# Max sweeps begun among the zb, u and za projections, and half of the merge placed among the last 512 queries' attention

## What was changed

64 sweeps are placed among the zb, u and za tiles, the first 40 of them on one pair of PSUM banks. The za tiles come in the order 3, 0, 1, 2 of their feature slices. The remaining 96 sweeps are spread over the first 24 units. Merge tiles 0 to 15 cover tokens 0 to 1023 and stand among the last 8 units; they use PSUM banks 4 to 7 alone. Tiles 16 to 31 cover the other tokens, after attention. The merge weights are loaded and cast once for each half. In the last 8 units the logarithm is taken once for a pair of heads. The late weight pieces have four staging buffers instead of two.

```diff
-FIRST = 16
-def attention_plan():
+ZORD = (3, 0, 1, 2)
+ONE_BANK = 40
+EARLY = 16
...
+    plan = []
+    group = 0
+    def sweeps(n):
+        nonlocal group
+        for _ in range(n):
+            plan.append(("max",) + groups[group][0:2] + (group,))
+            group += 1
+    for p in range(4):
+        if p == 0:
+            plan += [("zb", 0, 0), ("zb", 0, 1), ("u", 0, 0), ("u", 0, 1)]
+            sweeps(1)
+            for what, tc in (("zb", 2), ("zb", 3), ("u", 2), ("u", 3)):
+                plan.append((what, 0, tc))
+                sweeps(1)
+            sweeps(1)
+            continue
+        for tc in range(NT):
+            plan += [("mix", p - 1, tc), ("zb", p, tc)]
+            sweeps(1)
+        plan.append(("yb", p - 1))
+        for tc in range(NT):
+            plan.append(("u", p, tc))
+            sweeps(2 - tc % 2)
+    for q in range(4):
+        for tc in range(NT):
+            if q == 0:
+                plan.append(("mix", 3, tc))
+            plan.append(("za", q, tc))
+            sweeps(2 if q else 1)
+        if q == 0:
+            plan.append(("yb", 3))
...
-        if group < len(groups) and groups[group][0] < now + NU:
+        if group < len(groups):
             late = swept * all_exps < weighed * all_sweeps or groups[group][0] < now + 2
+        elif tile < len(tiles) and 7 in gated:
+            what, it = tiles[tile]
+            ready = max(gated[7], freed.get((what, it - 1), sweep_end[-1]) + SIGNAL)
+            late = merged * late_exps < late_weighed * all_tiles
+            choice.append((max(ready - pe - 48, 0), 0 if late else 3, "tile"))
...
+        def gates(it):
+            return (rests[it % 2], rests[2 + it % 2]) if it < EARLY else (TA[it % 3], TB[it % 3])
+        def gates_free(it):
+            return it - 1 if it < EARLY else 0 if it < EARLY + 3 else it - 2
+        def merge_of(it):
+            return (it % 16) // 2, 2 * (it // 16) + it % 2
+        def merge_bank(it):
+            return 4 if it < EARLY else 4 * (it % 2)
+        def bank_last(it):
+            return it - 1 if it < EARLY else it - 2
...
-        g_in = [0] * 36
+        g_in = [0] * 60
         def group(i):
-            g_in[i] = piece(w_g[i], 1024, ring(i), 128)
-        for i in range(12 + NRING):
+            g_in[i] = piece(w_g[i if i < 36 else i - 24], 1024, ring(i), 128)
+        def group_of(it, r_):
+            return 12 + 24 * (it // EARLY) + 3 * merge_of(it)[0] + r_
+        for i in range(36 + NRING):
             group(i)
         o_in = []
...
+        NLATE = g_in[36 + NRING + 2] - 1
         def stage(i):
-            return i % NEARLY if i < NE else (i - NE) % 2
+            if i < NE:
+                return i % NEARLY
+            return (i - NE) % 2 if i < NLATE else PLAIN[(i - NLATE) % 4]
...
+        def sweep_bank(n):
+            return 4 if n < ONE_BANK else 4 + 2 * (n % 2)
...
+            for s_ in plan:
+                if s_[0] == "max" and s_[2] == len(unit_groups(UNITS[s_[1]][0])) - 1:
+                    scatter_row(s_[1])
+                g = closes(s_)
+                if g is not None:
+                    load(g_in[g + NRING + 2] - 1)
...
+                elif s_[0] == "b":
+                    add(s_[1])
+                if s_[0] in ("ga", "gb", "b") and closes(s_) is not None:
+                    cast_group(closes(s_) + NRING)
...
             def sweep(u, k_, g):
                 c, h = UNITS[u]
                 i, seg = unit_groups(c)[k_]
-                b = 4 + 2 * (g % 2)
-                if g >= 2:
+                b = sweep_bank(g)
+                if g == 0:
+                    w.wait_ge(v_v1, V_DONE[5])
+                    w.wait_ge(d_kpe, 64)
+                    w.wait_ge(d_rot, 128)
+                elif g <= ONE_BANK:
+                    w.wait_ge(v_max, max_done[g - 1])
+                else:
+                    w.wait_ge(v_mix, 16)
                     w.wait_ge(v_max, max_done[g - 2])
                 for k in range(2):
                     t = 4 * c + 2 * i + k
...
-            w.wait_ge(a_zb, 16)
-            w.wait_ge(a_u, 16)
-            w.wait_ge(v_mix, 16)
-            w.wait_ge(d_kpe, 64)
-            w.wait_ge(d_rot, 128)
-            for p in range(4):
-                w.wait_ge(g_cast, g_in[8 + p])
-                for tc in range(NT):
+            def gate(it):
+                b, last = merge_bank(it), bank_last(it)
+                m, tc = merge_of(it)
+                if it == 0:
+                    w.wait_ge(v_max, max_done[len(max_done) - 1])
+                if it == EARLY:
+                    w.wait_ge(v_o, 32)
+                    w.wait_ge(a_ln, 32)
+                w.wait_ge(g_cast, g_in[group_of(it, 0)])
+                w.wait_ge(a_m, 2 * last + 1)
+                project(ring(group_of(it, 0)), tc, ps[:, b, :]).then_inc(p_ga, 1)
+            def gate_b(it):
+                b, last = merge_bank(it), bank_last(it)
+                m, tc = merge_of(it)
+                w.wait_ge(g_cast, g_in[group_of(it, 1)])
+                w.wait_ge(a_m, 2 * last + 2)
+                project(ring(group_of(it, 1)), tc, ps[:, b + 1, :]).then_inc(p_gb, 1)
+            def product(it):
+                b, last = merge_bank(it), bank_last(it)
+                m, tc = merge_of(it)
+                wab = ring(group_of(it, 2))
+                w.wait_ge(g_cast, g_in[group_of(it, 2)])
+                w.wait_ge(g_ya, 8 * tc + 8)
+                w.wait_ge(v_m, 2 * last + 1)
+                for p in range(4):
+                    i = e.matmul(ps[:, b + 2, :], lhsT=wab[:, p, :], rhs=ya(p, tc), start=p == 0, stop=p == 3)
+                i.then_inc(p_a, 1)
+            def product_b(it):
...
-            w.wait_ge(a_m, 64)
-            w.wait_ge(v_m, 64)
             for t in range(16):
-                w.wait_ge(g_add, 28 + t // 4 + 1)
+                w.wait_ge(a_m, 62 if t < 2 else 64)
+                w.wait_ge(v_m, 62 if t < 2 else 64)
+                w.wait_ge(g_add, (EARLY - 1, EARLY, 31, 32)[t // 4])
...
+            def opened(it, k):
+                m, tc = merge_of(it)
+                if it == 0:
+                    w.wait_ge(g_ya, 16)
+                w.wait_ge(g_add, gates_free(it))
+                w.wait_ge((p_ga, p_gb)[k], it + 1)
+                e.activation(out=gates(it)[k], in_=twos(ps[:, merge_bank(it) + k, :]), func=AF.Tanh,
+                             bias=bmh[:, 16 + 8 * k + m:17 + 8 * k + m], scale=0.5).then_inc(a_m, 1)
...
-                    e.activation(out=L2[pp % 2][orow, :], in_=ps[drow, 2 + u % 2, :], func=AF.Ln).then_inc(a_ln, 1)
+                    e.activation(out=L2[pp % 2][orow, :], in_=ps[drow, 2 + u % 2, :],
+                                 func=AF.Ln if u < 24 else AF.Copy).then_inc(a_ln, 1)
                     if u % 2 == 1:
                         w.wait_ge(a_ln, u + 1)
+                        if u >= 24:
+                            e.activation(out=L2[pp % 2], in_=L2[pp % 2], func=AF.Ln).then_inc(a_l2, 1)
+                            w.wait_ge(a_l2, u // 2 - 11)
                         e.activation(out=L2[pp % 2], in_=L2[pp % 2], func=AF.Exp, scale=-1.0).then_inc(a_rd, 1)
...
+                if s_[0] == "mix":
+                    mix_out(s_[1], s_[2])
+                    if s_[2]:
+                        branch_out(s_[1], s_[2] - 1)
+                elif s_[0] == "yb":
+                    branch_out(s_[1], 3)
+                elif s_[0] in ("a", "b"):
+                    multiplied(s_[1], ("a", "b").index(s_[0]))
...
```

More of the change, by code:

```diff
@@ L86, in sweep_time @@
         return (400 if whole else 800) + 2.5 * (a + b)
-    plan = [("max",) + groups[n][0:2] + (n,) for n in range(FIRST)]
+    LAST = 24
     pe = act = dve = pool = 0
-    exp_end, sweep_end, row_there, sums_free, gated = [], [0] * FIRST, {}, {}, {}
-    for u in range(8):
+    exp_end, sweep_end, row_there, sums_free, gated = [], [0] * group, {}, {}, {}
+    for u in range(groups[group][0]):
         row_there[u] = 0
     pending = []
[L94 to L98, removed]
+    tiles = [(what, it) for it in range(EARLY) for what in ("ga", "gb", "a", "b")]
+    freed = {}
+    tile = 0
+    all_sweeps = sum(sweep_time(n) for n in range(group, len(groups)))
+    all_exps = sum(exp_time(n) for n in range(len(slots)) if slots[n][0] < LAST)
+    all_tiles = 2 * len(tiles)
+    late_exps = sum(exp_time(n) for n in range(len(slots)) if LAST <= slots[n][0])
+    swept = weighed = late_weighed = merged = 0
+    while len(exp_end) < len(slots) or pending or tile < len(tiles):
         slot = len(exp_end)
@@ L121, in attention_plan @@
             pending.append((u, j, slot))
-            if u < len(UNITS) - 2:
+            if u < LAST:
                 weighed += exp_time(slot)
+            else:
+                late_weighed += exp_time(slot)
         elif what == "pv":
@@ L134, in attention_plan @@
                 if u % 2 == 1:
-                    act += 1510
+                    act += 1510 + (4500 if u >= LAST else 0)
```

(186 more changed lines are left out.)

103 lines of the change are left out of this document (32 added, 71 removed).

## The computation

```python
h = x @ w_in + b_in                     # 2048 tokens, D_MODEL 1024
c_q, c_kv, k_pe, z_a, u, v, z_b, g_a, g_b = split_columns(h)
# 8 heads, q and k of 64 + 32 (rotary), v of 64, causal softmax over 2048 tokens
y_a = mla_attention(c_q, c_kv, k_pe, cos, sin, ...) * silu(z_a)
# per 128-token chunk and group: tril(w_s) @ layer_norm(gelu(v)) + b_s
y_b = gelu(u) * mixed * silu(z_b)
merged = sigmoid(g_a) * (y_a @ w_oa) + sigmoid(g_b) * (y_b @ w_ob)      # 512 -> 1024 each
x = layer_norm(DN_ALPHA * x + merged @ w_out)
```

## The kernel as it stood

| what | value |
|---|---|
| time, median of 3 runs | 726.25 us (725.93 to 726.26) |
| span of the profiled execution, slowest core | 720.0 us (8 cores: 717.0 to 720.0) |
| its mean granted TensorE clock, by core | 0.976 to 0.983 |
| TensorE busy | 641.7 us, 89% |
| VectorE busy | 412.9 us, 57% |
| ScalarE busy | 395.1 us, 55% |
| GpSimd busy | 257.8 us, 36% |
| tanh of a gate, 128x512 (L1079, L1082) | 687 ns each, 64 of them |
| exp of a 128x512 score tile (L1063), 252 to 486 us | 594 ns each |
| one table load of ScalarE (L1063) | 1283 ns |
| TensorE's wait for VectorE's L1258 ahead of za | 4.2 us, once |
| DMA rate in the first 40 us | 288 GB/s |
| DMA landing of one 512 KB piece of w_g | 4.4 us, median |

### Profiler output for the unedited kernel

How to read it: one execution, slowest core, us unless ns; L and a number is a source line. 1 busy time by engine, 2 the same in 40 slices (tenths; PEclk the granted TensorE clock), 3 DMA queues, 4 the chain that set the end, 5 groups by cost and what they waited for, 6 DMA issues and landing times.

```text
span 720.0 us, 11362 instructions; the slowest of 8 cores (717.0 to 720.0 us)
## 1 busy us (share of the span) xinstructions
PE 641.7 (89%) x3150; PEld 286.9 (40%) x3210; DVE 412.9 (57%) x658; ACT 395.1 (55%) x674; POOL 257.8 (36%) x260
## 2 busy tenths in 40 slices
PE   3798979969979978999999999879999999999993
PEld 1343324424434534444444344324444444444441
DVE  5765768733354478888888888602222222223776
ACT  0565774674533378878778788873222222323664
POOL 4654233534540124211111111103444444443986
PEclk9999999979998999999999999999999999999997
DMA  8973034302221000010000000000644444511634
GB/s 262 302 229 103 15 104 104 118 1 63 84 63 56 29 3 1 1 61 1 2 1 1 2 1 1 1 1 1 204 176 147 127 137 122 171 59 30 234 147 176
DMA packets 26637, 60.15 MB, mean 84 GB/s; under 512 B 3152, under 2 KB 14928, under 8 KB 26448
## 3 DMA queue, kind: packets, MB, share of 16 engines
q1 hardware_dynamic: 26144, 58.96, 25.4%
q10 hardware_dynamic: 432, 0.45, 0.3%
HBM read 48.85 MB, written 8.39 MB: 79 GB/s over the span
## 4 chain that ended last, share of the span: by engine, by line
PE 72%; issue 8%; ACT 7%; DVE 6%; DMA 4%; POOL 1%; DVEq 0%; SPq 0%; ACTq 0%; POOLq 0%
PE ps L650 27%; PE ps L884 9%; PE ps L935 8%; PE ps L849 6%; PE ps L897 6%; PE ps L923 4%; PE ps L919 4%; DMA wst<-xTc 3%; ACT tmp L1063 3%; PE ps L665 2%; PE ps L792 2%; ACT ZA L1029 1%; DVE ZA L1228 1%; DVE mx L1278 1%; DMA wst<-w_v 1%
## 5 line engine op out<-in xcount | busy, mean ns | idle before, releaser
L650 PE MATMUL ps<-xTb,wbf 128*128 128x512 bf16 x874 | 206.8, 386 | 13.2 <-DVE ZA L1258 4.2
L1063 ACT ACTIVATE tmp<-ps 128x512 bf16<-128x512 f32 (+1 forms) x320 | 159.2, 531 | 40.5 <-PE ps L884 19.7
L650 PEld LDWEIGHTS ps<-xTb,wbf 128*128 128x128 bf16 x896 | 86.9, 99 | 116.7 <-issue 18.3
L884 PE MATMUL ps<-qT,kT 97*128 97x512 bf16 (+1 forms) x320 | 110.0, 349 | 21.4 <-ACT tmp L1063 16.8
L1278 DVE TENSOR_REDUCE mx<-ps 128x2 f32<-128x1024 f32 x96 | 113.7, 1215 | 4.9 <-PE ps L849 3.4
L897 PE MATMUL ps<-tmp,Vp 128*128 128x512 bf16 (+3 forms) x299 | 96.8, 347 | 0.2
L1302 DVE SCALAR_TENSOR_TENSOR Vp<-Vp,ps 128x512 f32<-128x512 f32 x32 | 22.0, 688 | 126.6 <-PE ps L923 126.6
L849 PE MATMUL ps<-kT,qT 96*128 96x512 bf16 (+2 forms) x320 | 89.1, 347 | 2.8 <-DVE mx L1278 2.0
L600 POOL TENSOR_TENSOR tmp<-tmp,ZA 128x512 f32<-128x512 f32 x16 | 20.2, 1265 | 192.1 <-ACT tmp L1072 192.1
L1282 DVE TENSOR_REDUCE mx<-ps 128x1 f32<-128x128 f32 (+3 forms) x128 | 56.7, 484 | 35.3 <-PE ps L852 34.8
L612 POOL TENSOR_TENSOR kT<-Vp 128x512 bf16<-128x512 f32 x32 | 40.5, 1265 | 82.3 <-DVE Vp L1304 82.3
(11 more groups left out here) (144 smaller groups left out, 867.2 us busy)
## 6 DMA issues: line engine op xcount, KB each, us to landing
wst<-w_g SPq DMA_DIRECT2D x36, 512.0 KB, 4.4
out<-xTb SPq DMA_DIRECT2D x15, 512.0 KB, 2.6
wst<-w_o SPq DMA_DIRECT2D x8, 512.0 KB, 6.3
qT<-x SPq DMA_DIRECT2D x8, 512.0 KB, 5.6
wst<-xTc SPq DMA_DIRECT2D x7, 512.0 KB, 8.4
qT<-xTc SPq DMA_DIRECT2D x6, 512.0 KB, 10.7
wst<-w_v SPq DMA_DIRECT2D x4, 512.0 KB, 5.9
qT<-nmT SPq DMA_DIRECT2D x128, 0.2 KB
```

What stands on the lines that cost most here:

```text
L650: i = e.matmul(dst, lhsT=lhsT[:, dk, :], rhs=xTb[:, dk, ts(tc)], start=dk == 0, stop=dk == 7)
L884: i = e.matmul(ps[:, slot % 2, c0:512], lhsT=kT[0:97, h, j * 128:(j + 1) * 128], rhs=qT[0:97, h, c * 512 + c0:(c + 1) * 512], start=True, ...
L1063: e.activation(out=PT[slot % NP][:, c0:512], in_=ps[:, slot % 2, c0:512], func=AF.Exp, scale=QSCALE).then_inc(a_exp, 1)
```

## Timing with the edit

New time over old: 0.9919, so faster.

| | before | after |
|---|---|---|
| time, median (range, runs) | 725.93 us (723.68 to 726.26, 5) | 719.98 us (718.92 to 721.74, 5) |
| ratio, 95% interval | | 0.9919 (0.9896 to 0.9943) |
| span, slowest core | 720.0 us | 720.2 us |
| span, median of each die | 718.7 and 718.2 us | 714.7 and 714.9 us |

The change saves 6 us; 14 us were forecast. One of the four executions of the kernel with only 16 early sweeps, further down, took 804.65 us with one die at a granted clock of 0.81; its median of 716.49 us counts that execution, its ratio does not. The slowest core of the profiled execution after is core 5, whose start-up loads ran late: its first zb tile begins at 145.0 us, those of the other cores at 135.6 to 140.6 us. So both kernels are read on core 6, where that tile begins at 139.3 us before and 140.0 us after.

The account below looks back on a forecast made before the run. The prediction took VectorE to bound the first 24 heads and TensorE the last 8 with merge tiles. 126 + 140 + 139 + 83 = 488 us against 502 us saved 14 us: 712 us, range 697 to 729 us.

Parts of the forecast that it names:

- Projections: Projections before attention: 48 added sweeps and waits for reduces, less a wait ahead of za, turn 102 into about 126 us.
- matmul time moves along with the sweeps: Projections: each of the 48 added sweeps costs TensorE about 0.4 us by its columns, 19 us in all.
- the wait for the reduce on one pair of banks: Projections: a second sweep in a row waits for the first one's reduce, 1.2 us, some eight times.
- First 24 heads: Attention's first 24 heads: VectorE falls from 184 to about 120 us, taking 140 us at 86%; exps and TensorE about 110 each.
- Last 8 heads with 16 merge tiles: End of attention: TensorE needs 83 us for tiles and 51 us for scores and values; about 139 us, bound by TensorE.
- Second half of the merge: After attention: the other 16 merge tiles take 83 us.
- The fear of late weights: Second half of the merge: late reloaded weights hold it by 8 us, part of the slower case.
- The premise that only idle time can be won: Projections through merge: no matmul goes away, so only TensorE's idle time can be won.
- the fourth term: Second half of the merge: the 83 us for the other 16 tiles in the sum of 488 us.
- The strongest way to slower: First 24 heads couple worse, 155 us, and late weights cost 8 us; merge ends near 735 us; slower given 0.18.

## Looking back

### Why the prediction was wrong

The kernel went from 725.93 to 719.98 us, ratio 0.9919 (0.9896 to 0.9943), where 712 us and 14 us saved were forecast. Faster was right, the size was not.

**What the change wins, and by what.** The change moved 48 more sweeps (the passes that find the row maxima of the scores) ahead of attention, into the projections, and placed 16 of the 32 merge tiles among the last 8 heads. The gain hangs on the placing of the merge tiles; the early sweeps add nothing to it. With only 16 early sweeps, as before, and the merge tiles left in attention, the kernel took 716.49 us, ratio 0.9873 (0.984 to 0.9906), at least the whole gain; there the 16 tiles shared their time with the last three heads and not with eight. With the merge tiles put back behind attention and the early sweeps kept, it took 748.57 us, ratio 1.034 (1.0316 to 1.0364): the last 8 heads then leave TensorE idle 19 of 92 us, and with tiles among them it is idle 5 of 143 us. The 48 sweeps that moved cost 28 us in the projections and give back 26 us in attention. Not all of the gain is the placing: a pause of TensorE ahead of the za projections went too, and its clock, 0.91 over the 40 us around it before, is now 1.00. With 16 early sweeps 2.0 of the 7.7 us saved lay in the projections, 4.6 us in attention with the placed tiles.

**Projections: forecast to grow from 102 to 126 us, by 24 us.** Measured 115.0 to 141.0 us from the first zb tile on, 26 us longer. That matmul time moves along with the sweeps was right, and so was the wait for the reduce on one pair of banks, 9.7 us in the trace. Not foreseen was that zb with two banks instead of three waits 6.7 us for its silu, where it was 3.6 us, nor that the clock would rise with the pause ahead of za gone, which made the 26 us smaller than they would have been.

**First 24 heads: forecast at 140 us, bound by VectorE at 86%, with TensorE and ScalarE at about 110 us each.** Measured 141.9 us with VectorE at 87%. The number held and the reason was false, which the number hid; that it held is luck. TensorE was busy 130.2 us and ScalarE 115.9. The forecast's own rows pointed to more for TensorE: TensorE was busy 208 us in attention before, and less the 19 us of the sweeps that leave and the 51 us of the last 8 heads that is 138 us, not 110. A small slip beside it: the 48 sweeps are 28 wide and 20 narrow ones, not 27 and 21. With the wide reduces halved VectorE was busy 33 us less and the stretch stayed at 141.9 us. Halved exps, 24 us less for ScalarE, took 7.9 us off it (at a granted clock of 0.98 where it was 1.00), and 11 us less of sweep matmuls took off 3.8 us, while TensorE's waits for exps rose from 8.7 to 15.2 us. So it hangs on TensorE and ScalarE together and on neither alone. The order of the kernel fits this, as a score waits for the exp two before it, whose PSUM bank it takes; but no run changed the number of score banks, and that this is the reason stays open.

The Trainium skill, "Perfetto Trace Analysis", section "Identifying the Most-Contended Engine", reads the bottleneck off occupancy, with the reservation that TensorE's busy share says little of its headroom. Here VectorE was the busiest engine beside TensorE, 87% against ScalarE's 82%, and the less binding of the two; the measurement decides.

**Last 8 heads with 16 merge tiles: forecast at 139 us, bound by TensorE.** Measured 142.7 us with TensorE busy 137.5. The mechanism was right; the term was 4 us too small. It was summed from columns at the pace of the merge, 134 us; TensorE was busy 137.5 us and idle 5.2 us, 3.4 us of it before scores that waited for an exp. ScalarE, forecast at 114 us, was busy 101.

**Second half of the merge: forecast at 83 us.** Measured 82.9 us. The fear of late weights did not come true: 235 GB/s and no wait.

**The step that failed** is in the first 24 heads: VectorE was taken to bound them, with TensorE put at about 110 us. TensorE was busy 130.2 of 141.9 us there, and 33 us less for VectorE changed nothing. On it rested that work taken from VectorE in attention is time won, some 14 us of TensorE's idle time. None was won: on the six cores of each kernel whose matmul records are complete, TensorE was idle 35.5 to 37.3 us over these stages before and 37.1 to 38.1 us after. The premise that only idle time can be won failed too, as the 5.7 us that core 5 saved in these stages are 5.5 us of busy time, for at most 3.6 us of which the clock ahead of za accounts; the rest stays open. In the sum "126 + 140 + 139 + 83 = 488 us against 502 us, 14 us saved" this shows as growth of the projections low by 2 us, the first 24 heads by 2 and the last 8 by 4, while the fourth term held; 8 us are more than half of the 14 us that were to be left. The strongest way to slower, 155 us for the first 24 heads and 8 us of late weights, showed in neither term.

### What to carry to other kernels

A change that moves work between stages of an engine that is nearly full in both moves that engine's time along with it; count its idle time in both stages first, and give a forecast of a small difference of large terms the error of the terms. Before busy or idle times of TensorE are compared, see that the traces have as many matmul records as weight loads: core 6, with 60 missing before, showed 40.6 us of idle time falling to 37.2, where complete cores show no fall. A pause of TensorE can cost more than its length: with the 3.9 us one ahead of za went a granted clock of 0.91. An engine with the highest share next to TensorE is not thereby what binds: halve its work and see. When a change has two parts, undo each alone: here the kernel without the early sweeps kept all of the gain, and the one without the placed tiles was slower than before.

### What the runs showed of the hardware that was not expected

With its sweep matmuls halved in width TensorE's busy time in the first 24 heads fell from 130.2 to 119.2 us, and 6.5 of those 11 us came back as waits for ScalarE.

A pause of 3.9 us ahead of the za projections came with a mean granted clock of 0.91 in the 40 us around it, on all eight cores; where the pause was gone, the clock was 1.00 through the projections from 170 us on.

A switch of ScalarE's tables cost its 1.28 us and no more. In the timeline of ScalarE after the change (start, length, line, operation) the load begins 20 ns after the exps and the tanh 10 ns after the load:

```profile
464.76 1.07 ACT L1216 ACTIVATE tmp<-ps 128x512 bf16<-128x512 f32 x2
465.85 1.28 ACT L1201 ACT_TABLE_LOAD   x1
467.14 1.27 ACT L1201 ACTIVATE ZA<-ps,bmh 128x512 f32<-128x512 f32 x2
```

The Trainium skill, "ScalarE: Activation LUTs", section "What ACT_TABLE_LOAD costs", adds a drain of about 1380 ns to every switch; this trace shows none, and here the measurement decides.
